# First stage of a decoder step: order of the squares' sums, of group 2's high parts and of the roots

## The chip, the cores and the metric

One Trainium2 chip with eight cores, all of which run the same program on their own data. A core has TensorE (matmul), VectorE, ScalarE, GpSimd and SyncE, each with an instruction stream of its own; they wait for each other on semaphores. In the profile's rows they are called PE, DVE, ACT, POOL and SP (SPq where SyncE only issues a DMA). The time of a run is that of the slowest core, in microseconds (us). Smaller is better.

## What is computed

One inference step of a decoder trunk with two layers, for a prompt of 1024 tokens and, per core, 4 tokens of a sample. The first stage is the input side of layer 0's convolution mixer:

```python
def rmsnorm(x, g):
    xf = x.astype(jnp.float32)
    y = xf * lax.rsqrt(jnp.mean(xf * xf, axis=-1, keepdims=True) + RMS_EPS)
    return (y * g.astype(jnp.float32)).astype(x.dtype)

def conv_mixer(h, state_a, state_b, w_in, wa, ba, lng, lnb, wb, w_out):
    u = h @ w_in                      # h = rmsnorm(x, mix_pre_gain)
    a_val, a_gate, b_gate, c_gate, b_in = jnp.split(u, ...)
    glu = a_val * jax.nn.sigmoid(a_gate)
    apad = jnp.concatenate([state_a.astype(glu.dtype), glu], axis=1)
    a = jax.nn.silu(layernorm(causal_dwconv(apad, wa) + ba, lng, lnb))   # 31 taps
    z = c_gate * b_in
    zpad = jnp.concatenate([state_b.astype(z.dtype), z], axis=1)
    b = b_gate * causal_dwconv(zpad, wb)                                 # 3 taps
    out = jnp.concatenate([a, b], axis=-1) @ w_out
```

Behind it come the output projection, a gated feed-forward layer, latent attention, and the second feed-forward layer.

## The kernel before

Tokens lie along the free axis in three groups of 344, 344 and 340 columns; the 1024 features lie as 8 chunks of 128 partitions. Every product is made in three passes of a split number (high parts times high, high times low, low times high), so a block of 128 output columns is 24 matmuls for a group and 72 for all three. The mixer's input projection has 20 such blocks. `CONV_SEQ` gives their order: A_GATE and A_VAL of channel chunk 0, then of 1, 2, 3, then the C_GATE, B_IN and B_GATE blocks. A block's results lie in one of two sets of three PSUM banks, so block n can start on a group when block n - 2 has been taken out of that bank (the semaphore `taken`).

The root of the mean square is not applied to x. The products are made with x times the gain, and the reciprocal root `x_rstd` (in the place of chunk 0 of x, `c.y[:, 0, :]`, called residual in the rows) is multiplied in afterwards: on the gates by VectorE (`scale_gate`, L860), and on the sigmoids by GpSimd (L736).

Work of the first stage up to block 2, by function (g is the group):
- `high_x` (ScalarE, L651) and `low_x` (VectorE, L868) make the operands' high and low parts, a chunk at a time, eight per group, with a semaphore per two chunks.
- `stream.high` (ScalarE, L319) and `stream.low` (L324) do the same for a weight block: block 0 on VectorE in two halves (L887), blocks 1, 2 and all later ones on GpSimd.
- `first_product(n, g)` (TensorE, L531 to L533) is block n of 0 and 1 for one group; they run group by group.
- `square_x` (ScalarE, L658), `fold_x` (VectorE, L876 and L878, 8 chunks to 4 and to 2), `sum_x` (TensorE, L542, with a matrix of ones), `root_x` (ScalarE, L663) and `invert_x` (VectorE, L882) make `x_rstd`. `square_x(g)` overwrites what `sum_x(g - 1)` reads, so it waits for it.
- `take(n)` (ScalarE, L605 and L608) is the sigmoid of a gate or the copy of another block out of PSUM. GpSimd then multiplies value and sigmoid (L740, into a_prompt, and L741 for the sample, into a_sample).
- `convolve(i)` (VectorE, L801 and L810) runs the 31 taps of channel chunk i. Of chunks 1, 2 and 3 the first 6, 9 and 12 taps (`EARLY_TAPS`) are made elsewhere: the product on ScalarE (L639, L646), the addition on GpSimd (L768).
- `GATES_AT` is a table that says ahead of which tap of VectorE's order `scale_gate` of chunks 1, 2 and 3 stands.
- Before block 16 (`LN_SUMS`), TensorE sums the convolution over channels for the layer norm (L560), which needs all four chunks.

Each engine's order is its program order, written out by hand; nothing is reordered. SyncE issues the loads in the order written: parameters, weights of block 0 and x of group 0 in pieces, block 1, x of group 1, block 2, x of group 2, then states and the further blocks as their buffers come free.

Of the kernel before, what the change touches and what calls it, by code (L numbers as in the profile page):

```python
# [25 lines left out]
GROUPS = 3  # L26
# [348 lines left out]
def front_stage(nc, c, t):  # L375
# [3 lines left out]
    with ExitStack() as ctx:  # L379
# [78 lines left out]

        GATES_AT = {(0, 7): 1, (0, 24): 2, (1, 14): 3}
        LATE_GATES = (2, 3)  # L460
# [52 lines left out]
        def _(pe):  # L513
# [22 lines left out]
            def sum_x(g):  # L536
                pe.wait_ge(constants_set, 3)
                pe.wait_ge(x_folded, 2 * g + 2)
                if g >= 2:
                    pe.wait_ge(x_root_set, g - 1)  # L540
                for k in range(2):
                    mm = pe.matmul(x_total[g % 2][:, 0:c.widths[g]], c.ones[:], first_squares[0][:, k, 0:c.widths[g]], start=(k == 0), stop=(k == 1))  # L542
                mm.then_inc(x_summed, 1)

            for g in range(GROUPS):
                first_product(0, g)
                if g == 1:
                    sum_x(0)
                first_product(1, g)
                if g == 2:  # L550
                    sum_x(1)
                    sum_x(2)

# [20 lines left out]
        def _(act):  # L574
# [73 lines left out]
            def high_x(g, j):  # L648
                act.wait_ge(x_landed[g][j * len(x_landed[g]) // QUARTERS], 16)
                for k in range(j * PER_QUARTER, (j + 1) * PER_QUARTER):  # L650
                    ins = act.activation(c.hi[:, k, c.groups[g]], c.y[:, k, c.groups[g]], ACT.Copy, scale=c.param[:, ROW_MIX_PRE + k:ROW_MIX_PRE + k + 1])  # L651
                ins.then_inc(operand_hi, 1)
# [12 lines left out]
            act.wait_ge(constants_set, 3)  # L665
            act.copy(table_warm[:], c.eps[:, 0:1])
            act.wait_ge(w0_first_landed, 16)
# [13 lines left out]
            root_x(0)  # L681
            stream.high(act, 2)
            for j in range(QUARTERS):
                high_x(2, j)
            square_x(2)
            root_x(1)
# [15 lines left out]
        def _(pool):  # L702
# [24 lines left out]
            pool.memset(zpad[0][:, 0:PAD_B], 0.0).then_inc(pads_set, 1)  # L727
            pool.wait_ge(stream.lo_set, 1)
            for n in range(1, RAW):
                stream.low(pool, n)  # L730
            pool.wait_ge(x_rstd_set, GROUPS)
            pool.memset(apad[:, :, 0:PAD_A], 0.0).then_inc(pads_set, 1)
            for n, (s, i) in enumerate(CONV_SEQ):
                if s == A_GATE:
                    wait_taken(pool, (A_GATE, i))
                    pool.tensor_tensor(sig[i % 2], sig[i % 2], x_rstd, ALU.mult).then_inc(sig_scaled, 1)  # L736
# [50 lines left out]
        def _(dve):  # L787
# [65 lines left out]

            def scale_gate(i):
                n = place[A_GATE, i]
                if i >= 2:
                    dve.wait_ge(glu_done, 2 * (i - 1))
                for g in range(GROUPS):
                    dve.wait_ge(done, done_count(n, g))
                    dve.tensor_tensor(sig[i % 2][:, c.groups[g]], bank[n % 2][g][:, 0:c.widths[g]], x_rstd[:, c.groups[g]], ALU.mult).then_inc(gate_scaled, 1)  # L860
# [33 lines left out]
            low_x(0, 2)  # L894
            low_x(0, 3)
            fold_x(0)
            for j in range(QUARTERS):
                low_x(1, j)
            fold_x(1)
            invert_x(0)  # L900
            for j in range(QUARTERS):
                low_x(2, j)
            fold_x(2)
            invert_x(1)
            invert_x(2)
            dve.wait_ge(x_rstd_set, GROUPS)
            scale_gate(0)
            dve.wait_ge(pads_set, 2)
# [1606 lines left out]
```

## Time and profile before

| | us |
|---|---|
| runs shown, median (lowest to highest) | 1555.13 (1551.32 to 1575.58) |
| profiled execution, its time | 1562.08 |
| profiled execution, span of the slowest core (core 6) | 1560.2 |
| spans of the eight cores | 1541.0 to 1560.2 |

| engine | busy us (share of the span) |
|---|---|
| TensorE | 1453.5 (93%) |
| VectorE | 638.7 (41%) |
| ScalarE | 381.5 (24%) |
| GpSimd | 417.7 (27%) |

The span in 40 slices of 39 us, each digit the busy share in tenths (PEclk: the granted TensorE clock in tenths of full speed):

```profile
PE   5799979899899999999999999999998968888998
DVE  5497986407653131322323132231337553222112
ACT  5235324324440202021120202112033222212001
POOL 1279981513321113131211303122144310001000
PEclk9899998999878899999999999999999988999999
```

The first stage is the first 7 or 8 slices. In them TensorE is not full, and VectorE and GpSimd are at 70 to 90% in slices 3 to 6; behind them TensorE is at 9 nearly everywhere, and the other engines are not. Busy shares over the whole span say little of the first stage; its rows are read from the trace by stretch.

### The profile page before, as it was taken

The numbers are of one execution on the slowest core, as the hardware profiler recorded it, in microseconds if no ns is written. First come the engines' busy times: TensorE is split into PE (matmuls) and PEld (weight loads), VectorE is DVE, ScalarE is ACT, GpSimd is POOL, SyncE is SP. The second block draws the span as 40 slices with busy tenths as digits, with TensorE's granted clock in tenths as the row PEclk, the third lists the DMA queues.
The fourth block names the chain that finished last, engine by engine and source line by source line (L and its number), as shares of the span: only waits on it lengthen the run. The fifth ranks groups of instructions, "written<-read, shape, count | busy, mean of one in ns | idle before, by whom it ended". The sixth has DMA issues, their size and how long they took to land. (4 is left out here: it accounts for less than half of the span.)

```text
span 1560.2 us, 21391 instructions; the slowest of 8 cores (1541.0 to 1560.2 us)
## 1 busy us (share of the span) xinstructions
PE 1453.5 (93%) x9018; PEld 1387.8 (89%) x9018; DVE 638.7 (41%) x964; ACT 381.5 (24%) x600; POOL 417.7 (27%) x221
## 2 busy tenths in 40 slices
PE   5799979899899999999999999999998968888998
PEld 5799878898889999999999999999997856548998
DVE  5497986407653131322323132231337553222112
ACT  5235324324440202021120202112033222212001
POOL 1279981513321113131211303122144310001000
PEclk9899998999878899999999999999999988999999
DMA  6011111240201012020202202021120056109791
GB/s 195 28 39 33 41 42 40 83 134 1 68 28 41 28 55 66 22 77 15 68 28 55 68 28 68 27 56 30 52 68 14 1 181 202 44 0 316 253 295 41
DMA packets 80550, 114.31 MB, mean 73 GB/s; under 512 B 9092, under 2 KB 67208, under 8 KB 75464
## 3 DMA queue, kind: packets, MB, share of 16 engines
q1 hardware_dynamic: 80024, 107.71, 23.1%
q0 software_dynamic: 432, 5.24, 1.0%
q8 instruction: 72, 1.18, 0.3%
q14 instruction: 22, 0.18, 0.0%
HBM read 110.95 MB, written 1.99 MB: 72 GB/s over the span
## 5 line engine op out<-in xcount | busy, mean ns | idle before, releaser
L324 POOL TENSOR_TENSOR w_lo<-w_raw,w_hi 128x1024 fp32r<-128x1024 f32 x81 | 196.5, 2428 | 613.4 <-ACT w_hi L319 613.4
L63 PE MATMUL gate_bank<-operand_hi,w_hi 128*128 128x344 f32 (+1 forms) x560 | 183.1, 327 | 8.9 <-DVE operand_lo L246 3.7
L64 PE MATMUL gate_bank<-operand_lo,w_hi 128*128 128x344 f32 (+1 forms) x560 | 183.0, 327 | 0.0
L65 PE MATMUL gate_bank<-operand_hi,w_lo 128*128 128x344 f32 (+1 forms) x560 | 182.5, 326 | 0.0
L63 PE MATMUL up_bank<-operand_hi,w_hi 128*128 128x344 f32 (+1 forms) x536 | 174.4, 325 | 3.0 <-DVE operand_lo L251 3.0
L64 PE MATMUL up_bank<-operand_lo,w_hi 128*128 128x344 f32 (+1 forms) x536 | 173.9, 324 | 0.0
L65 PE MATMUL up_bank<-operand_hi,w_lo 128*128 128x344 f32 (+1 forms) x536 | 173.5, 324 | 0.0
L1501 DVE TENSOR_TENSOR summed<-summed,down_bank 128x344 f32<-128x344 f32 (+1 forms) x224 | 114.5, 512 | 97.3 <-PE down_bank L65 97.3
L63 PE MATMUL proj<-operand_hi,w_hi 128*128 128x344 f32 (+1 forms) x432 | 141.3, 327 | 9.6 <-POOL w_lo L324 5.4
L64 PE MATMUL proj<-operand_lo,w_hi 128*128 128x344 f32 (+1 forms) x432 | 140.0, 324 | 0.0
L65 PE MATMUL proj<-operand_hi,w_lo 128*128 128x344 f32 (+1 forms) x432 | 139.6, 323 | 0.0
L1381 ACT CAST hidden_hi<-hidden 128x344 fp32r<-128x344 f32 (+1 forms) x66 | 31.6, 479 | 416.9 <-DVE hidden L1483 416.9
L63 PEld LDWEIGHTS gate_bank<-operand_hi,w_hi 128*128 128x128 f32 x560 | 109.4, 195 | 10.8 <-issue 10.6
L810 DVE SCALAR_TENSOR_TENSOR tap_sum<-a_prompt,params,tap_sum 128x1024 f32<-128x1024 f32 x89 | 114.8, 1290 | 3.0
L1483 DVE TENSOR_TENSOR hidden<-up_bank,hidden 128x344 f32<-128x344 f32 (+1 forms) x66 | 34.0, 515 | 190.8 <-PE up_bank L65 189.0
L64 PEld LDWEIGHTS gate_bank<-operand_lo,w_hi 128*128 128x128 f32 x560 | 109.4, 195 | 0.1
L65 PEld LDWEIGHTS gate_bank<-operand_hi,w_lo 128*128 128x128 f32 x560 | 109.5, 196 | 0.0
L63 PEld LDWEIGHTS up_bank<-operand_hi,w_hi 128*128 128x128 f32 x536 | 103.5, 193 | 3.7 <-issue 3.3
L64 PEld LDWEIGHTS up_bank<-operand_lo,w_hi 128*128 128x128 f32 x536 | 103.5, 193 | 0.5
L65 PEld LDWEIGHTS up_bank<-operand_hi,w_lo 128*128 128x128 f32 x536 | 103.5, 193 | 0.0
L63 PEld LDWEIGHTS proj<-operand_hi,w_hi 128*128 128x128 f32 x432 | 83.0, 192 | 12.2 <-POOL w_lo L324 6.6
L319 ACT CAST w_hi<-w_raw 128x1024 fp32r<-128x1024 f32 x81 | 84.3, 1042 | 30.9 <-DMA w_raw<-in_conv_blocks 17.1
(346 smaller groups left out, 2926.9 us busy)
## 6 DMA issues: line engine op xcount, KB each, us to landing
w_raw<-in_conv_blocks SPq DMA_DIRECT2D x27, 512.0 KB, 5.9
w_raw<-in_w_ffn_gate SPq DMA_DIRECT2D x22, 512.0 KB, 4.9
w_raw<-in_w_ffn_up SPq DMA_DIRECT2D x22, 512.0 KB, 4.9
w_raw<-in_w_ffn_down SPq DMA_DIRECT2D x22, 512.0 KB, 3.5
w_gate<-in_own_gate_tiled SPq DMA_DIRECT2D x11, 1024.0 KB, 7.6
w_up<-in_own_up_tiled SPq DMA_DIRECT2D x11, 1024.0 KB, 10.8
w_down<-in_own_down_tiled SPq DMA_DIRECT2D x11, 1024.0 KB, 13.3
summed<-in_w_o_tiled SPq DMA_DIRECT2D x1, 4096.0 KB, 33.8
```

The costliest lines, as they stand in the source:

```text
L63: pe.matmul(out, w_hi(k), x_hi(k), start=(k == 0), stop=False)
L64: pe.matmul(out, w_hi(k), x_lo(k), start=False, stop=False)
L65: mm = pe.matmul(out, w_lo(k), x_hi(k), start=False, stop=(k == chunks - 1))
L319: act.copy(self.c.w_hi[self.slots(n)][:], self.c.raw[r][:]).then_inc(self.hi_set, 1)
L324: pool.tensor_tensor(self.c.w_lo[s][:], self.c.raw[r][:], self.c.w_hi[s][:].bitcast(F32), ALU.subtract).then_inc(self.lo_set, 1)
L810: dve.scalar_tensor_tensor(out=out, in0=apad[:, i, w:w + SEQ], scalar=wcol, in1=before, op0=ALU.mult, op1=ALU.add).then_inc(tap, 1)
L1381: act.copy(hid_hi[:, f % 2, c.groups[g]], hidden[:, c.groups[g]]).then_inc(hid_hi_set, 1)
L1483: dve.tensor_tensor(hidden[:, c.groups[g]], up_bank[g][:, 0:c.widths[g]], hidden[:, c.groups[g]], ALU.mult).then_inc(hidden_set, 1)
L1501: dve.tensor_tensor(out, out, part, ALU.add).then_inc(down_added, 1)
```

## The change

The diff:

```diff
-        GATES_AT = {(0, 7): 1, (0, 24): 2, (1, 14): 3}
+        GATES_AT = {(0, 6): 1, (0, 22): 2, (1, 12): 3}
@@ TensorE
             for g in range(GROUPS):
                 first_product(0, g)
-                if g == 1:
-                    sum_x(0)
                 first_product(1, g)
-                if g == 2:
-                    sum_x(1)
-                    sum_x(2)
+                sum_x(g)
@@ ScalarE
-            act.copy(table_warm[:], c.eps[:, 0:1])
+            act.activation(table_warm[:], c.eps[:, 0:1], ACT.Sqrt)
@@
             square_x(1)
             root_x(0)
-            stream.high(act, 2)
             for j in range(QUARTERS):
                 high_x(2, j)
+            stream.high(act, 2)
             square_x(2)
             root_x(1)
             root_x(2)
@@ GpSimd
-            pool.wait_ge(stream.lo_set, 1)
-            for n in range(1, RAW):
-                stream.low(pool, n)
-            pool.wait_ge(x_rstd_set, GROUPS)
+            pool.wait_ge(stream.lo_set, 2)
+            stream.low(pool, 2)
+            pool.wait_ge(x_summed, GROUPS)
             pool.memset(apad[:, :, 0:PAD_A], 0.0).then_inc(pads_set, 1)
             for n, (s, i) in enumerate(CONV_SEQ):
-                if s == A_GATE:
+                if (s, i) == (A_GATE, 0):
+                    for g in range(GROUPS):
+                        pool.wait_ge(taken, g + 1)
+                        ins = pool.tensor_tensor(sig[0][:, c.groups[g]], sig[0][:, c.groups[g]], x_rstd[:, c.groups[g]], ALU.mult)
+                    ins.then_inc(sig_scaled, 1)
+                elif s == A_GATE:
                     wait_taken(pool, (A_GATE, i))
                     pool.tensor_tensor(sig[i % 2], sig[i % 2], x_rstd, ALU.mult).then_inc(sig_scaled, 1)
@@ VectorE
-            def scale_gate(i):
+            def scale_gate(i, only=None):
                 n = place[A_GATE, i]
                 if i >= 2:
                     dve.wait_ge(glu_done, 2 * (i - 1))
-                for g in range(GROUPS):
+                for g in range(GROUPS) if only is None else (only,):
@@
             low_x(0, 3)
+            stream.low(dve, 1)
             fold_x(0)
             for j in range(QUARTERS):
                 low_x(1, j)
             fold_x(1)
-            invert_x(0)
             for j in range(QUARTERS):
                 low_x(2, j)
-            fold_x(2)
-            invert_x(1)
-            invert_x(2)
-            dve.wait_ge(x_rstd_set, GROUPS)
-            scale_gate(0)
+            for g in range(GROUPS):
+                if g == 2:
+                    fold_x(2)
+                invert_x(g)
+                dve.wait_ge(x_rstd_set, g + 1)
+                scale_gate(0, g)
```

Every group's sum of squares now stands behind the group's two products. ScalarE's first table load is asked for by a root, and the high parts of group 2 stand ahead of the high part of weight block 2. The low part of block 1 is made on VectorE, that of block 2 stays on GpSimd. VectorE inverts and scales gate 0 group by group, with the fold of group 2 behind the gates of groups 0 and 1. GpSimd scales the first sigmoid in three pieces. The gates of chunks 1, 2 and 3 stand one, two and two taps further ahead. `EARLY_TAPS` and everything behind it is as it was.

VectorE's order between the folds of group 1 and the taps, as a difference (a_prompt holds the squares here; L868 is low_x, L882 the reciprocal, L860 the gate, L876 and L878 the fold):

```order
 L878 TENSOR_TENSOR a_prompt<-a_prompt 128x688
+L868 SCALAR_TENSOR_TENSOR operand_lo<-residual,params,operand_hi 128x340 x8
 L882 RECIPROCAL residual<-residual 128x344
-L868 SCALAR_TENSOR_TENSOR operand_lo<-residual,params,operand_hi 128x340 x8
+L860 TENSOR_TENSOR gates<-proj,residual 128x344
+L882 RECIPROCAL residual<-residual 128x344
+L860 TENSOR_TENSOR gates<-proj,residual 128x344
 L876 TENSOR_TENSOR a_prompt<-a_prompt 128x4x340
 L878 TENSOR_TENSOR a_prompt<-a_prompt 128x2x340
-L882 RECIPROCAL residual<-residual 128x344
 L882 RECIPROCAL residual<-residual 128x340
```

The low parts of group 2 moved ahead of the first reciprocal, and two reciprocals with their gates ahead of the fold of group 2.

ScalarE's order of before, from the high part of block 1 on:

```order
L319 CAST w_hi<-w_raw 128x1024
L658 ACTIVATE a_prompt<-residual 128x1376 x2
L651 ACTIVATE operand_hi<-residual,params 128x344 x8
L658 ACTIVATE a_prompt<-residual 128x1376 x2
L663 ACT_TABLE_LOAD
L663 ACTIVATE residual<-tap_sum,rms_and_layer_eps 128x344
L319 CAST w_hi<-w_raw 128x1024
L651 ACTIVATE operand_hi<-residual,params 128x340 x8
L658 ACTIVATE a_prompt<-residual 128x4x340 x2
```

And the same place after the change, where the functions stand four lines further up:

```order
L319 CAST w_hi<-w_raw 128x1024
L654 ACTIVATE a_prompt<-residual 128x1376 x2
L647 ACTIVATE operand_hi<-residual,params 128x344 x8
L654 ACTIVATE a_prompt<-residual 128x1376 x2
L659 ACTIVATE residual<-tap_sum,rms_and_layer_eps 128x344
L647 ACTIVATE operand_hi<-residual,params 128x340 x8
L319 CAST w_hi<-w_raw 128x1024
L654 ACTIVATE a_prompt<-residual 128x4x340 x2
```

The table load ahead of the first root is gone, and the cast of block 2 changed places with the eight high parts of group 2.

## Rows read from the trace of the kernel before

**Rows 1.** Windows of core 6: stretch, length, busy time (count) by engine, PEclk, DMA share, GB/s

```profile
core 6: us, PE busy (x) PEld busy (x) DVE busy (x) ACT busy (x) POOL busy (x), PEclk, DMA share, GB/s
160.00:210.00 50.00, 44.81 (x273) 43.98 (x272) 42.43 (x32) 18.18 (x25) 48.06 (x35) 0.97 0.14 32
...
440.00:480.00 40.00, 36.27 (x190) 35.30 (x189) 16.47 (x24) 16.53 (x24) 9.58 (x5) 0.76 0.19 53
...
167.00:181.00 14.00, 13.10 (x74) 12.83 (x73) 13.63 (x11) 5.33 (x7) 13.24 (x13) 0.88 0.19 40
```

**Rows 2.** TensorE's waits, 0 to 420 us: waiting, releaser, us in total, times, longest

```profile
PE proj L531 <- DVE operand_lo L868: 15.7, 2, 10.7
PE tap_sum L560 <- DVE summed L920: 9.9, 1, 9.9
PE proj L63 <- POOL w_lo L324: 5.4, 4, 2.6
```

**Rows 3.** Timeline of TensorE: start, us, line, out<-in, count [idle before <-releaser]

```profile
17.79 0.42 PE L531 MATMUL proj<-operand_hi,w_hi 128*128 128x344 f32 x1 [0.35 <-POOL w_lo L324]
...
25.46 1.32 PE L542 MATMUL tap_sum<-a_prompt,ones_sb 128*128 128x344 f32 x4
...
35.63 0.62 PE L531 MATMUL proj<-operand_hi,w_hi 128*128 128x340 f32 x1 [5.08 <-DVE operand_lo L868]
...
51.98 2.60 PE L542 MATMUL tap_sum<-a_prompt,ones_sb 128*128 128x340 f32 x4 [5.21 <-issue]
58.69 0.62 PE L63 MATMUL proj<-operand_hi,w_hi 128*128 128x344 f32 x1 [4.11 <-ACT gates L605]
...
166.30 0.42 PE L63 MATMUL proj<-operand_hi,w_hi 128*128 128x344 f32 x1 [2.65 <-POOL w_lo L324]
```

**Rows 4.** Timeline of ScalarE, 26 to 55 us

```profile
26.82 2.60 ACT L658 ACTIVATE a_prompt<-residual 128x1376 f32<-128x1376 f32 x2 [4.67 <-PE tap_sum L542]
29.44 1.28 ACT L663 ACT_TABLE_LOAD   x1
...
32.11 3.87 ACT L651 ACTIVATE operand_hi<-residual,params 128x340 fp32r<-128x340 f32 x8
...
54.62 0.54 ACT L663 ACTIVATE residual<-tap_sum,rms_and_layer_eps 128x340 f32<-128x340 f32 x1 [4.82 <-PE tap_sum L542]
```

**Rows 5.** Timeline of VectorE, 29 to 67 us

```profile
29.45 1.59 DVE L876 TENSOR_TENSOR a_prompt<-a_prompt 128x1376 f32<-128x1376 f32 x1 [5.32 <-ACT a_prompt L658]
...
34.08 4.31 DVE L868 SCALAR_TENSOR_TENSOR operand_lo<-residual,params,operand_hi 128x340 fp32r<-128x340 f32 x8
...
55.20 2.28 DVE L882 RECIPROCAL residual<-residual 128x340 f32<-128x340 f32 x1 [1.11 <-ACT residual L663]
...
66.81 1.35 DVE L801 TENSOR_SCALAR tap_sum<-a_prompt,params 128x1024 f32<-128x1024 f32 x1 [7.95 <-POOL a_sample L741]
```

**Rows 6.** Loads of x (line 477): issue durations, first and last start, time to landing

```profile
L477 SPq DMA_DIRECT2D residual<-in_x_turned x8: 433/672/2450, 1.7 to 11.0; - x8
...
DMA to landing us min/median/max: 6.5/9.8/14.2
```

**Rows 7.** Timelines of GpSimd and VectorE around 261 us, an overlap of both

```profile
260.54 2.41 POOL L324 TENSOR_TENSOR w_lo<-w_raw,w_hi 128x1024 fp32r<-128x1024 f32 x1
...
261.88 2.52 DVE L935 TENSOR_TENSOR summed<-summed,a_prompt 128x1376 f32<-128x1376 f32 x1
```

**Rows 8.** Timeline of VectorE: gate 2, the first tap of chunk 1, the sample's taps

```profile
99.68 1.35 DVE L860 TENSOR_TENSOR gates<-proj,residual 128x344 f32<-128x344 f32 x3
...
111.64 3.31 DVE L810 SCALAR_TENSOR_TENSOR tap_sum<-a_prompt,params,summed 128x1024 f32<-128x1024 f32 x1 [1.48 <-POOL summed L768]
...
155.91 0.67 DVE L815 TENSOR_REDUCE summed<-summed 128x16 f32<-128x496 f32 x1 [8.03 <-POOL summed L749]
```

**Rows 9.** Timeline of GpSimd: its scaling of sigmoid 2

```profile
101.63 2.42 POOL L736 TENSOR_TENSOR gates<-gates,residual 128x1028 f32<-128x1028 f32 x1 [4.59 <-ACT gates L605]
```

**Rows 10.** Timeline of TensorE: last matmuls of blocks 4 and 6

```profile
95.11 0.32 PE L65 MATMUL proj<-operand_hi,w_lo 128*128 128x340 f32 x1
...
117.68 0.32 PE L65 MATMUL proj<-operand_hi,w_lo 128*128 128x340 f32 x1
```

## Prediction

> **What bounds the kernel now.** I read the spans of the cores first: 1541.0 to 1560.2 us, so every core does the same work and none waits for another. The busy shares by window say where an engine is full: GpSimd has 48.06 us of work in the 50 us from 160 to 210, TensorE 44.81 [rows 1]. Then TensorE's waits of the first 420 us by releaser [rows 2]: 15.7 us for the low parts of x (10.7 of it at the start, which the change leaves alone), 9.9 us in front of the layer-norm sums, which VectorE's convolution taps release, and 5.4 us for low parts of weights that GpSimd makes. These and the first stage's holes in TensorE's timeline [rows 3] are what can be gained: 5.08 us before group 2, 5.21 between the second and the third sum of squares, 4.11 before block 2. From 66.81 us on [rows 5] VectorE runs taps nearly without a break, and where it waits (8.03 us at 155.91, 1.48 at 111.64 [rows 8]) it waits for GpSimd. So the stage ends on this chain: x high and low, sum of squares, root, reciprocal, gate, GLU on GpSimd, 97 taps on VectorE, GpSimd's early sums and scalings between them. TensorE is ahead of it, by 9.9 us at the layer-norm sums. Behind these sums VectorE, ScalarE and TensorE hand over to each other and then TensorE is the bound, so a chain that is earlier there ends earlier by as much.
>
> **The change, part by part.** I follow the times on this core.
>
> Block 1's low weights go from GpSimd to VectorE, which is idle there. Before, TensorE had waited 0.35 us for them and gone on at 17.79 [rows 3]; now it goes on at 17.4.
>
> sum_x(0) moves ahead of product (0, 1). A block of three groups lasts 11.3 us (two blocks between 95.11 and 117.68 [rows 10]), so one product 3.8. Product (1, 0) ends at 21.2, and the four passes of the sum (1.32 us [rows 3]) at 22.5. Before, they ended at 26.8. ScalarE waited for exactly this sum [rows 4]: its squares of group 1 (2.60) now take 22.5 to 25.1. VectorE folds them: 1.59 [rows 5] and, at half the columns, some 0.9, to 27.6.
>
> ScalarE's next rows: root_x(0) without a table load. The load of 1.28 us [rows 4] is gone from the order of its instructions, because the first load already fetches the set of the root. Then high_x(2) (3.87 us) before the weights: 25.6 to 29.5. It can, if x is there: the last of these loads is issued at 11.0 and the slowest landing takes 14.2 [rows 6], so 25.2. That is a cover of 0.4 us only. The weights' high part (1.0) ends at 30.5. None of this is on the path, as VectorE is busy with the fold until 27.6; if the table load stayed, it would cost nothing here.
>
> VectorE makes the low parts of group 2 from 27.6 on: eight in 4.31 us [rows 5], of which some 0.3 is a first instruction that stood behind GpSimd. They would end at 31.6. But GpSimd starts block 2's low weights at 30.5, in the middle of them. What an overlap costs is in [rows 7]: GpSimd's instruction runs from 260.54 to 262.95, VectorE's, with two inputs in SBUF, is recorded from 261.88 and takes 2.52 us where 128x1376 takes 1.59 [rows 5]. It ended 1.45 us after GpSimd's did: it stood still until then. Here the last two of the eight would stand until 33.0 and end at 34.0. Between 0 (GpSimd yields to a stream of VectorE instructions) and 2.4 (it does not) I take 2.4, since the row shows the latter. The Trainium skill says it more strictly, in "SBUF — State Buffer", section "SBUF: two separate sides": the port pair that VectorE and GpSimd share is a lock held for the whole instruction, and the other blocks fully. By that rule the sum is the one below; without it, it would be 2.4 us better. It speaks against putting GpSimd's cast where the change puts it.
>
> Then, on VectorE: reciprocal of group 0 (2.3 [rows 5]) to 36.3, its gate (a third of 1.35 [rows 8]) to 36.8, the same of group 1 to 39.6, and only now fold_x(2), to 42.1. Meanwhile TensorE has done (0, 1) and (1, 1) by 30.1, sum_x(1) by 31.4, (0, 2) by 35.1 (its last quarter waits for the low parts of 34.0) and (1, 2) by 38.9. ScalarE has squared group 2 by 34.0 and taken root 1 by 34.5, both before VectorE asks. sum_x(2) starts at 42.1 after 3.2 us of idle TensorE. At full clock such a sum is out after 1.36 us (25.46 to ScalarE's 26.82 [rows 3, 4]), at half clock after 2.64 (51.98 to 54.62). The half clock (1.2 instead of 2.4 GHz) followed idle stretches of 5.21, 4.11 and, at 166.30, of 2.65 us, after which 167 to 181 has a mean of 0.88 [rows 1, 3]. My 3.2 is longer than the last of these, so I take 2.64, with 1.36 as the other bound. Root 2 starts at 44.7, reciprocal 45.3 to 47.6, gate to 48.1. Before, the reciprocal of group 2 began at 55.20, and the three gates ended at 58.9.
>
> From the last gate to the first tap it was 7.9 us before (58.9 to 66.81 [rows 5]). GpSimd's scaling of the whole sigmoid (2.42 [rows 9]) is now three pieces, of which one, some 0.9, is left behind the last sigmoid. So 6.4 to 6.6, and the taps start at 54.7: 12.1 us earlier. Bounds of a piece are a third and a half of 2.42, so 0.8 to 1.2. Block 2 starts behind the first sigmoid, which needs root 2 and a table load of 1.28: 47.2 in place of 58.69, 11.5 us earlier.
>
> GATES_AT: gate 2 comes two taps earlier in VectorE's order. A tap is 1.32 us (24 of them and one gate lie between 66.81 and 99.68), so 2.64. GpSimd stood idle 4.59 us for this gate [rows 9] and is full afterwards. VectorE's stops at 111.64 and 155.91, and TensorE's 5.4 us for low weights, follow GpSimd. So these 2.6 us are carried through. Does the gate find its product? Block 4 ended at 95.4 [rows 10], now at 83.9; the gate stands at 99.68 - 12.1 - 2.6 = 85.0. Block 6 ends at 106.5 and gate 3 comes at about 107 to 108. Both hold, with 1 us of cover; without it VectorE would wait in its own order. TensorE's 9.9 us before the sums stay.
>
> Sum: 12.1 + 2.6 = 14.7 us. This execution has a span of 1560.2 us and a time of 1562.1; it goes to 1545.5 and 1547.4. The median of the runs shown is 1555.1, and is taken to 1540.4.
>
> **The rivals.** (1) The sum as it stands, 13.5 to 16 us: 45 in 100.
> (2) The two costs that I took at their bad ends are not there: GpSimd's cast does not stop VectorE (2.4), or TensorE keeps its clock for sum_x(2) (1.3). Gain 16 to 18.4 us, 1537 to 1539. For it: nothing in the profile shows GpSimd cutting into a running series. 22 in 100.
> (3) The gates find no product: TensorE's block 4 ends 1.1 us ahead of gate 2 in my sum, and block 2 starts 0.6 us less early than the taps. Or x of group 2 lands later on some core. Then the 2.6 us or part of them are lost: gain 9 to 13.5, 1542 to 1546. 18 in 100.
> (4) The stage gains but the end gets less: the slowest core spends other stretches at a lower clock, as here at 440 to 480 (0.76 [rows 1]). Gain 0 to 9, 1546 to 1555. 9 in 100.
> (5) Slower than before: TensorE does not get its clock back in block 2. At half clock a block takes up to 22.6 instead of 11.3 us, and gates 1 to 3 wait in VectorE's order for blocks 2, 4 and 6. With 1.1 us of cover and 14.7 gained, it decides from 15.8 / 11.3 = 1.4 blocks, some 32 us at 1.2 GHz; four blocks would end 29 us above the time of now. For it the mean of 0.76 from 440 to 480, against it that the stage's windows after its waits have 0.97 and, with a wait of 2.65 us just ahead, 0.88 [rows 1]: the low clock ended within microseconds each time. 3 in 100.
> (6) More than 2%: it needs 31 us, which is more than all holes of the first 66 us that the change touches. 3 in 100.
>
> **How the numbers follow.** Predicted: 1540.5 us. The range takes in cases 1 to 3 and the scatter of the runs shown, of which the two lower ones lie at 1551.3 and 1555.1: 1551.3 less 18.4 is 1533, with 2 us for a clock that is kept elsewhere 1531; upwards 1555.1 less 9 is 1546, and the profiled time of case 1 is 1547.4, so 1549. About 2% is what a measurement of this kernel can tell from no change, here 31 us. Faster by over 2% is case 6: 0.03. Slower by over 2% is a part of case 5, and a disturbed measurement: 0.03. Within 2%: 0.94.
>
> **What would show each step.** sum_x(0) at 21 and sum_x(1) at about 30 us on TensorE, with no idle stretch before the end of (1, 2) except one below 1 us. ScalarE without a load at its first root. VectorE's low parts of group 2 longer than 4.3 us, with one instruction of over 2 us beside GpSimd's cast: else case 2. sum_x(2) at 42, 2.6 us long. First tap at 54.7. GpSimd's wait before gate 2 at about 87 instead of 101.63; VectorE's stop of 155.91 at about 141. A VectorE wait for TensorE at a gate says case 3. The prediction fails if TensorE's end of the stage moves by much less than VectorE's first tap does, or if the sums of squares are not what group 2 waited for.

## The result and the profile after

The changed kernel takes 1546.13 us (median of 11 runs, 1538.28 to 1686.09) beside 1553.21 us for the kernel before on the same chip (11 runs, 1551.32 to 1688.6). The ratio is 0.994 with a 95% interval of 0.9913 to 0.9966: 9.3 us faster (5.3 to 13.5), where 14.7 were forecast. Some executions of either kernel are disturbed on a whole die (three of the 11 before, two of the 11 after, 1575.6 us and above); they are in the medians and not in the ratio. The profiled execution has a span of 1546.6 us against 1560.2 before, 13.6 less.

The page's slices of 39 us for the changed kernel, as in the part on the profile before, without ScalarE's (PEclk is again the granted clock in tenths):

```profile
PE   7899979999889999999999999999998968888998
DVE  6797896207653232241323224131347454212112
POOL 0489942413230303122130312213134310000000
PEclk9899878799999999999999999999999979989999
```

TensorE's first slice is at 7 instead of 5, GpSimd's first at 0 instead of 1, and VectorE's convolution ends a piece earlier. New are the 8, 7, 8 and 7 in PEclk from the fifth slice on. Not every core has them, as the spans and mean clocks show (four of the eight):

```profile
core 0: 1529.1 us, clock 0.973
...
core 3: 1546.6 us, clock 0.954
core 4: 1542.5 us, clock 0.958
...
core 7: 1529.3 us, clock 0.973
```

TensorE's waits of the first 420 us on core 3, the slowest, in the form of [rows 2]:

```profile
PE proj L531 <- DVE operand_lo L868: 10.6, 1, 10.6
PE tap_sum L556 <- DVE summed L921: 8.2, 1, 8.2
...
PE proj L63 <- POOL w_lo L324: 2.8, 2, 2.4
```

The wait for low parts of x went from 15.7 to 10.6 us (only the one at the start is left), that for low weights from 5.4 to 2.8, that ahead of the layer-norm sums from 9.9 to 8.2. TensorE's timeline on the same core, beside [rows 3]:

```profile
20.85 1.32 PE L542 MATMUL tap_sum<-a_prompt,ones_sb 128*128 128x344 f32 x4
...
29.57 1.32 PE L542 MATMUL tap_sum<-a_prompt,ones_sb 128*128 128x344 f32 x4
41.37 2.60 PE L542 MATMUL tap_sum<-a_prompt,ones_sb 128*128 128x340 f32 x4 [3.02 <-issue]
46.50 0.62 PE L63 MATMUL proj<-operand_hi,w_hi 128*128 128x344 f32 x1 [2.53 <-ACT gates L601]
```

The first sum of squares starts at 20.85 instead of 25.46, the third at 41.37 instead of 51.98, block 2 at 46.50 instead of 58.69. The hole of 5.08 us ahead of group 2 is gone.

The third sum takes 2.60 us on this core, as before. It does not on the others. On all eight cores it stands behind 2.96 to 3.04 us of idle TensorE, and it takes 1.38 us on six of them, 1.89 on core 1 and 2.60 only here. Core 0:

```profile
41.39 1.38 PE L542 MATMUL tap_sum<-a_prompt,ones_sb 128*128 128x340 f32 x4 [3.01 <-issue]
```

From 41 to 43 us the granted clock is 0.50 on core 3, 0.82 on core 1 and 1.00 on the other six, where it falls only behind the sum. In the kernel before, with 5.21 us of idle time, the sum took 2.60 us or 2.61 on all eight cores. ScalarE, beside [rows 4]:

```profile
22.21 2.60 ACT L654 ACTIVATE a_prompt<-residual 128x1376 f32<-128x1376 f32 x2 [0.35 <-PE tap_sum L542]
24.71 0.53 ACT L659 ACTIVATE residual<-tap_sum,rms_and_layer_eps 128x344 f32<-128x344 f32 x1
25.14 3.87 ACT L647 ACTIVATE operand_hi<-residual,params 128x340 fp32r<-128x340 f32 x8
28.90 1.05 ACT L319 CAST w_hi<-w_raw 128x1024 fp32r<-128x1024 f32 x1
...
44.01 0.55 ACT L659 ACTIVATE residual<-tap_sum,rms_and_layer_eps 128x340 f32<-128x340 f32 x1 [10.06 <-PE tap_sum L542]
```

VectorE, beside [rows 5] and [rows 8]:

```profile
27.27 6.09 DVE L868 SCALAR_TENSOR_TENSOR operand_lo<-residual,params,operand_hi 128x340 fp32r<-128x340 f32 x8
...
44.59 2.28 DVE L882 RECIPROCAL residual<-residual 128x340 f32<-128x340 f32 x1 [3.32 <-ACT residual L659]
...
54.09 1.35 DVE L801 TENSOR_SCALAR tap_sum<-a_prompt,params 128x1024 f32<-128x1024 f32 x1 [6.68 <-POOL a_sample L741]
...
84.30 1.35 DVE L860 TENSOR_TENSOR gates<-proj,residual 128x344 f32<-128x344 f32 x3
...
140.19 0.67 DVE L815 TENSOR_REDUCE summed<-summed 128x16 f32<-128x496 f32 x1 [7.68 <-POOL summed L749]
```

And GpSimd, beside [rows 9]:

```profile
30.10 2.40 POOL L324 TENSOR_TENSOR w_lo<-w_raw,w_hi 128x1024 fp32r<-128x1024 f32 x1 [29.05 <-ACT w_hi L319]
...
86.25 2.42 POOL L736 TENSOR_TENSOR gates<-gates,residual 128x1028 f32<-128x1028 f32 x1 [2.20 <-ACT gates L601]
```

Eight low parts take 6.09 us instead of 4.31, and GpSimd's cast at 30.10 lies inside them. It ends at 32.50, and VectorE's series 0.86 us later. The first tap is at 54.09, the sample's taps at 140.19 instead of 155.91.

The run gained less than the stage. Two windows tables show where some of it went, of core 3 and of core 0 of the same execution (columns as in [rows 1]):

```profile
170.00:216.00 46.00, 44.86 (x256) 44.56 (x254) 38.48 (x29) 12.67 (x21) 35.77 (x24) 0.81 0.14 35
...
295.00:328.00 33.00, 33.00 (x190) 33.00 (x189) 0.25 (x1) 8.96 (x14) 14.19 (x6) 0.81 0.76 223
450.00:900.00 450.00, 449.98 (x2869) 448.87 (x2870) 136.86 (x272) 74.27 (x118) 95.28 (x40) 1.00 0.19 49
```

```profile
170.00:216.00 46.00, 40.31 (x256) 39.76 (x254) 38.34 (x29) 11.84 (x19) 38.51 (x32) 0.98 0.16 37
...
295.00:328.00 33.00, 33.00 (x213) 33.00 (x212) 0.00 (x0) 7.15 (x14) 7.16 (x3) 1.00 0.44 142
450.00:900.00 450.00, 450.00 (x2871) 448.84 (x2870) 134.72 (x272) 72.28 (x116) 91.54 (x39) 1.00 0.16 46
```

From 170 to 216 us both cores do the same 256 matmuls; at 0.81 they take 44.86 us instead of 40.31. Most of it is hidden, because the convolution's chain on VectorE is the bound. From 295 to 328 nothing hides it: 190 matmuls instead of 213 in 33 us. Behind that both run alike. Core 3 ends 17.5 us after core 0. Not all of that is the clock, since the cores of a run without any such stretch end 9 to 12 us apart too; the four cores with it end 11.3 us later on average than the four without (1542.8 and 1531.5).

The hidden part is not free. Its price is in VectorE's last operation ahead of the layer-norm sums (L921) and in GpSimd's cast beside it, on core 3 and then on core 0:

```profile
220.38 2.60 DVE L921 TENSOR_TENSOR summed<-summed 128x1028 f32<-128x1028 f32 x1
219.55 2.34 POOL L324 TENSOR_TENSOR w_lo<-w_raw,w_hi 128x1024 fp32r<-128x1024 f32 x1
```

```profile
219.29 1.22 DVE L921 TENSOR_TENSOR summed<-summed 128x1028 f32<-128x1028 f32 x1
```

On core 0 the cast had started at 215.38 and was long over. With the lower clock it comes 4 us later and falls on L921. All four low-clock cores have L921 at 2.54 to 2.60 us, the other four at 1.22, and from the sample's taps to the layer-norm sums they need 82.9 us instead of 81.6.

How the gain arrives at the core's end, from these rows on all eight cores (mean and extremes before, then after):

| | before | after | gain |
|---|---|---|---|
| first tap | 66.6 (65.6 to 67.4) | 53.3 (52.8 to 54.1) | 13.3 |
| the sample's taps | 155.7 (154.7 to 156.5) | 139.4 (138.9 to 140.2) | 16.3 |
| layer-norm sums (TensorE's first) | 237.2 (236.2 to 238.1) | 221.7 (220.5 to 223.0) | 15.5 |
| end, cores at a clock of 0.966 or more | 1545.9 (6 cores) | 1531.5 (4 cores) | 14.4 |
| end, slowest core | 1560.2 | 1546.6 | 13.6 |

Of the nine runs after the change that the ratio uses, five have two or four cores with a mean clock below 0.962 (in four runs two, in the profiled one four), and their times are 1545.5 to 1552.9 us. The four runs without such a core are at 1538.3, 1540.5, 1541.1 and 1541.3.

### The profile page after: what moved, and what is told of

The parts are those of the page before. It is cut to its first block and busy times, and to the rows that moved or that the text cites. A ratio compares the mean times of both kernels' runs of the same rounds, so it can differ in the third digit from the quotient of the medians.

```text
span 1546.6 us, 21394 instructions; the slowest of 8 cores (1529.1 to 1546.6 us)
## 1 busy us (share of the span) xinstructions
PE 1449.0 (94%) x9018; PEld 1384.9 (90%) x9018; DVE 641.6 (41%) x965; ACT 380.4 (25%) x599; POOL 414.9 (27%) x222
## 3 DMA queue, kind: packets, MB, share of 16 engines
q8 instruction: 72, 1.18, 0.3%
## 5 line engine op out<-in xcount | busy, mean ns | idle before, releaser
L63 PE MATMUL proj<-operand_hi,w_hi 128*128 128x344 f32 (+1 forms) x432 | 145.4, 337 | 5.4 <-POOL w_lo L324 2.8
L64 PE MATMUL proj<-operand_lo,w_hi 128*128 128x344 f32 (+1 forms) x432 | 143.9, 333 | 0.0
L65 PE MATMUL proj<-operand_hi,w_lo 128*128 128x344 f32 (+1 forms) x432 | 143.6, 332 | 0.0
L63 PEld LDWEIGHTS proj<-operand_hi,w_hi 128*128 128x128 f32 x432 | 87.6, 203 | 7.5 <-issue 3.7
```

Of the source, the lines that this page charges most:

```text
L63: pe.matmul(out, w_hi(k), x_hi(k), start=(k == 0), stop=False)
L64: pe.matmul(out, w_hi(k), x_lo(k), start=False, stop=False)
L65: mm = pe.matmul(out, w_lo(k), x_hi(k), start=False, stop=(k == chunks - 1))
```

## The experiments

Two theories on why 9 and not 15 us reach the result. **A**: the stage gives what was forecast, and stretches at a granted clock of 0.81, which come and go with either kernel, lie in the times. **B**: the change brings them, for instance by fuller engines in the first 50 us. And a question within the sum: which of the edits gives the 12.1 us of the start, and what does GpSimd's cast cost. The kernels of a group ran on one chip; each is named by what differs. "Undisturbed cores" are the spans with a mean clock of at least 0.966 (my limit), taken out of all of a kernel's runs below 1620 us, and the time is their mean. There are 9 to 32 such spans per kernel, and the standard error of a mean is 0.7 to 1.5 us, so a difference of two means of less than some 2 us is not shown by them. "First tap" and "sample's taps" are the starts of these VectorE rows, as means over the eight profiled cores.

### The two kernels again

The kernel before, unchanged.

> The kernel before, unchanged, for the spans and clocks of every core in every run. Theory A (the stage gains about 15 us on every core, and the rest of the difference to the smaller measured gain is a stretch of lower TensorE clock on two cores of some runs, which comes whatever the kernel): some of these runs too have a pair of cores at a mean clock near 0.955 and 10 to 15 us longer than the others; the undisturbed cores are at 1541 to 1550, first tap at 66 to 67 us. Rival B (the denser start of the changed kernel calls the low clock): no run of this kernel has such a pair, or clearly fewer than the changed kernel's. Rival C (the gain is lost behind the stage): the undisturbed cores of both kernels are less than 12 us apart.

1578.61 us against 1576.23 of the same kernel, ratio 1.0012 (0.9983 to 1.0041). All its 13 runs below 1620 us have cores below 0.962. So the low clock comes without the change.

The changed kernel, unchanged.

> The changed kernel, unchanged, beside the kernel before on the same chip. Theory A: undisturbed cores at 1528 to 1539, median 1531, so 14 to 15 us below those of the kernel before; pairs at a mean clock near 0.955 about as often as there; first tap at 53 to 54. Rival B: such pairs in half of the runs, and none in the kernel before. Rival C: less than 12 us between the undisturbed cores.

1561.27 us (8 runs) beside 1576.23, 15.0 less by the medians of all runs; no interval stands on record for it. On this chip one die is at about 0.94 nearly always, in both kernels. Undisturbed cores: 1532.5 against 1545.1.

A third time, on another chip, beside the next group.

> The changed kernel once more, beside the kernel before, as the reference of the three that follow. Theory A (about 15 us on every core, and what the first comparison lacked came from stretches at a granted clock of 0.81 in some runs): the time is 13 to 17 us below the kernel before, the cores whose mean clock is above 0.966 in both are 15 to 16 us apart. Rival B (the change calls these stretches): fewer than 11 us.

1557.65 us, ratio 0.9882 (0.981 to 0.9954), undisturbed cores 1531.1 against 1545.5. So the three comparisons give 9.3, 15.0 and 18.7 us (1.18% of 1582.97; 7.3 to 30.1 by the interval) on the slowest core, while undisturbed cores gain 12.6 and 14.4 in the latter two: the wide scatter is the slowest core's. Theory A had expected somewhat more on undisturbed cores, 14 to 16 us, and the 12.6 are not far from the 12 below which a loss behind the stage (rival C) would have been the reading.

On these two chips every run of both kernels below 1620 us has cores below 0.962, and the changed kernel has rather fewer of them: 4.3 of 8 against 5.4 on the first, 6.3 against 7.1 on the second. B, that the change brings the low clock, is refuted there. It is not settled for the chip of the first comparison, where five of nine runs of the changed kernel have such cores and the eight runs before that the ratio uses lie at 1551.3 to 1555.1, well below the 1562.1 of the profiled execution that had a pair of them.

### The edits one by one

The intervals of the ratios are 1.0 to 2.3% wide here, more than most edits are worth, so the edits are told apart by the traces.

**Only the place of the sums.** The kernel before with one edit:

```diff
                 first_product(0, g)
-                if g == 1:
-                    sum_x(0)
                 first_product(1, g)
-                if g == 2:
-                    sum_x(1)
-                    sum_x(2)
+                sum_x(g)
```

> The kernel before with one edit: TensorE's sum_x(g) behind the two products of group g. Theory (the place of sum_x(0) and sum_x(1) is what held everything, and the other edits of the start are hidden or cancel): with the table load and block 2's cast still ahead of group 2's high parts, the low parts end at about 35 us, the last fold at 37.5, the last sum at 39.7 to 41, three reciprocals by 44, first tap at 53.2, so as early as in the changed kernel; layer-norm sums 13.6 us ahead of the kernel before, and the run too. Rival (the parts of the change add up): the table load 1.3, the cast 1.0 and the gates by group each delay the chain, so the first tap is at 56 to 57.

First tap 52.9 (52.6 to 53.2), as early as with all edits (53.3, and 53.0 on the same chip). Sample's taps 142.0. The third sum stands directly behind the products here and takes 1.30 us on all eight cores. Ratio 0.9888 (0.979 to 0.9985), undisturbed cores 1530.7.

**All but the place of the sums.** The changed kernel with the sums where they had been, the same edit backwards.

> The changed kernel with one edit undone: sum_x(0) between the products of group 1, sum_x(1) and sum_x(2) behind those of group 2. Theory (the sums' place is the change's gain at the start): the second sum is not out before 42 us, its root at 45, the last fold at 50, the last sum at half clock until 53, first tap at 63, 9 to 10 us later than in the changed kernel and only 3 to 4 us ahead of the kernel before; the run 9 to 10 us above the changed kernel's. Rival (the other edits carry half of it): first tap at 58 to 60.

First tap 65.4, against 66.6 in the kernel before; ratio 1.0003 (0.9938 to 1.0067), undisturbed cores 1545.0 against 1545.9. The rest of the change, without the sums' move, is worth 1.2 us at the first tap, where 3 to 4 were expected. With the new gates it is 4.2 us at the sample's taps (151.5 against 155.7) and 4.1 at the layer-norm sums (233.1 against 237.2). At the end only 0.9 us of this can be seen, with a standard error of 1.3. Here a chain that was earlier did not end the run earlier by as much, and the traces do not show why. Why the first tap moves so little is read from TensorE's timeline on its core 3:

```profile
42.20 1.32 PE L542 MATMUL tap_sum<-a_prompt,ones_sb 128*128 128x344 f32 x4
51.92 2.60 PE L542 MATMUL tap_sum<-a_prompt,ones_sb 128*128 128x340 f32 x4 [8.41 <-issue]
```

The second sum waits in TensorE's order until 42.20 (29.57 in the changed kernel). Root, reciprocal and gate of group 1 wait for it, and VectorE's fold of group 2 stands behind that gate, so the third sum comes 9.7 us after the second. "Group by group" on VectorE needs sums that come group by group.

**Sums and gates.** The kernel before with the sums' edit and the new `GATES_AT`.

> The kernel before with two edits: sum_x(g) behind the products of group g, and the new table of gates. Theory: together they give all that the change gives, first tap at 53.2, the sample's taps at 139 to 140, the run level with the changed kernel within 1 us. Rival: 3 us or more slower than the changed kernel.

First tap 53.5, sample's taps 140.0, layer-norm sums 221.6 (221.7 with the whole change); ratio 0.9885 (0.9821 to 0.9949), undisturbed cores 1529.6. These two edits give the whole change, as far as the stage and the end can tell.

**The changed kernel with the old gates.**

```diff
-        GATES_AT = {(0, 6): 1, (0, 22): 2, (1, 12): 3}
+        GATES_AT = {(0, 7): 1, (0, 24): 2, (1, 14): 3}
```

> The changed kernel with the table of gates of before, (0, 7), (0, 24), (1, 14). Theory: the first tap stays at 52 to 54 us, but gate 2 comes 2.6 us later, GpSimd's chain with it, VectorE's stop for the sample's taps ends 2.6 us later than in the changed kernel (at 142 to 143) and the layer-norm sums and the run are 2.6 us later. Rival (the gates' place is worth nothing, since they wait for TensorE): less than 1 us.

From the first tap to the sample's taps it is 88.6 us (140.9 - 52.3), against 86.1 in the changed kernel and 89.1 before: the gates give 2.5 to 3.0 us, 2.6 was the sum. From the kernel with only the sums' edit to the one with sums and gates it is 2.6 too (89.1 and 86.5). At the end the ratio of 0.9976 (0.9926 to 1.0025) would say some 15 us worse than the changed kernel (0.9882), far more than these 2.5 us. Undisturbed cores are at 1532.4 against 1531.1, which fits 2.5 us as well as no difference. That low-clock cores make up the rest of the ratio is likely and not shown.

### The cast inside the low parts

**GpSimd's cast behind VectorE's low parts.** In the changed kernel:

```diff
             pool.wait_ge(stream.lo_set, 2)
+            pool.wait_ge(operand_lo, QUARTERS * GROUPS)
             stream.low(pool, 2)
```

> The changed kernel, in which GpSimd starts block 2's low weights only when VectorE has made all low parts of x. Theory (the shared ports: VectorE stood still behind GpSimd's cast): the eight low parts of group 2 take 4.0 instead of 6.09 us, all that follows on VectorE is 2.1 earlier, sum_x(2) starts after about 1 us of idle TensorE and takes 1.3 instead of 2.6, so the first tap is at 50.7 instead of 54.1, and the end of the stage and the run 3.4 us earlier than the changed kernel. Rival 1 (the sum's half clock is there anyway): first tap at 52.0, 2.1 us gained. Rival 2 (the long row is VectorE's own): low parts still 6 us, nothing gained.

The eight low parts take 3.96 us instead of 6.09, so the cast costs VectorE 2.1. But the first tap is at 51.6, only 1.3 us earlier than 52.9 on the same chip, not 3.4. Two things are missing. The 1.3 us of a third sum at half clock were not there to be gained: in the changed kernel on this chip that sum already takes 1.38 us on seven cores and 1.58 on the last. And VectorE gives back part of its 2.1 us, waiting for ScalarE's root of group 1 (core 1):

```profile
34.81 2.30 DVE L883 RECIPROCAL residual<-residual 128x344 f32<-128x344 f32 x1 [1.14 <-ACT residual L659]
```

This wait is 1.14 or 1.15 us on cores 0 to 5 and 0.60 and 0.63 on cores 6 and 7; in the changed kernel there is none. The root waits for TensorE's second sum, and TensorE is busy for all of the 14 us from 25 to 39 at a granted clock of 0.82 to 0.89. Its third sum follows the products with no idle time on cores 6 and 7 (39.64 and 39.69) and 0.44 to 0.76 us behind them on the others. So at this clock TensorE's own products come up as a bound that 1.3 to 1.7 us of idle time had hidden.

**The same cast, and VectorE is not stopped.** GpSimd does not always get in. In the profiled execution of the third measurement of the changed kernel it did on seven cores. On core 1 of it VectorE's low parts run through, and it is GpSimd's cast that is 1 us longer (3.40 instead of 2.40):

```profile
26.98 3.95 DVE L868 SCALAR_TENSOR_TENSOR operand_lo<-residual,params,operand_hi 128x340 fp32r<-128x340 f32 x8
29.80 3.40 POOL L324 TENSOR_TENSOR w_lo<-w_raw,w_hi 128x1024 fp32r<-128x1024 f32 x1 [28.74 <-ACT w_hi L319]
```

Where it does not stop them the cast starts 2.82 or 2.83 us behind the first low part, and 2.81 to 2.85 us behind it where it does, so the start times do not tell the two cases apart. Over the four profiled executions with this order (three of the changed kernel, one with the old gates) VectorE is stopped on 29 of 32 cores. The other three have their first taps at 50.3 to 50.5 us where their neighbours have 51.8 to 54.4. Within one execution this shows what the stop is worth: 2.1 us, and the half clock of the third sum where it would have come.

**The table load put back.**

```diff
-            act.activation(table_warm[:], c.eps[:, 0:1], ACT.Sqrt)
+            act.copy(table_warm[:], c.eps[:, 0:1])
```

> The changed kernel with the old warming copy, so that the table load of 1.28 us stands ahead of ScalarE's first root again. Theory (the load is hidden, and what group 2's low parts lose is lost to GpSimd's cast): the cast of block 2 ends 1.3 us later, at 31.2, when VectorE has made all eight low parts; they take 4.0 to 4.5 instead of 6.1 us, and the first tap is 1 to 2 us EARLIER than in the changed kernel, at 51 to 52 where that has 53 to 54. Rival (a table load on the chain costs its time): first tap 1.3 us later, at 54.5 to 55.

A kernel with one more instruction on ScalarE is faster in this stage: first tap 51.2 against 53.0 to 53.3. Part of this is the third sum, which takes 1.38 us on all eight cores here and 1.38 to 2.61 in the changed kernel on this chip. Undisturbed cores are at 1529.6 against 1531.1, too close to tell apart at the end. The kernel's timelines on core 2, ScalarE, VectorE and GpSimd:

```profile
25.60 1.28 ACT L659 ACT_TABLE_LOAD   x1
26.89 0.55 ACT L659 ACTIVATE residual<-tap_sum,rms_and_layer_eps 128x344 f32<-128x344 f32 x1
27.34 3.87 ACT L647 ACTIVATE operand_hi<-residual,params 128x340 fp32r<-128x340 f32 x8
31.11 1.04 ACT L319 CAST w_hi<-w_raw 128x1024 fp32r<-128x1024 f32 x1
```

```profile
28.42 3.96 DVE L868 SCALAR_TENSOR_TENSOR operand_lo<-residual,params,operand_hi 128x340 fp32r<-128x340 f32 x8 [0.30 <-ACT operand_hi L647]
```

```profile
32.30 2.41 POOL L324 TENSOR_TENSOR w_lo<-w_raw,w_hi 128x1024 fp32r<-128x1024 f32 x1 [31.25 <-ACT w_hi L319]
```

The load pushes ScalarE's cast to 31.11 and GpSimd's to 32.30. VectorE's low parts end at 32.38, so almost nothing of them is left to be stopped; they take 3.95 or 3.96 us on all eight cores. Of the load itself VectorE sees 0.3 us, its wait for the first high part. The Trainium skill ("ScalarE: Activation LUTs", section "What ACT_TABLE_LOAD costs") counts some 1.38 us of drain on top of a load; here the next ACTIVATE starts 1.29 us after the load's start, which the load alone fills.

**The cast of block 2 ahead of the high parts.** The changed kernel with ScalarE's old order:

```diff
+            stream.high(act, 2)
             for j in range(QUARTERS):
                 high_x(2, j)
-            stream.high(act, 2)
```

> The changed kernel with block 2's cast ahead of group 2's high parts on ScalarE, as before. Theory (shared ports): GpSimd's low weights run from 26.2 to 28.6 and stop VectorE's fold of group 1 or the first low part by 1.3 us in place of 2.1 in the middle of the low parts, so the first tap is 0.5 to 1 us earlier than in the changed kernel. Rival (the high parts of group 2 are what VectorE needs first): first tap 1 us later.

A miss: first tap 53.2, no earlier than in the changed kernel. GpSimd's cast runs from 25.83 to 28.24 on core 2, and VectorE's timeline there shows what it met:

```profile
25.96 3.01 DVE L878 TENSOR_TENSOR a_prompt<-a_prompt 128x688 f32<-128x688 f32 x1
28.89 3.94 DVE L868 SCALAR_TENSOR_TENSOR operand_lo<-residual,params,operand_hi 128x340 fp32r<-128x340 f32 x8
```

The low parts are free, but the second fold takes 3.01 us instead of 0.88. The same 2.1 us are paid one operation earlier. Ratio 0.9944 (0.9828 to 1.0059), undisturbed cores 1531.4.

### A faster version

**The fold of group 2 before the first gate, GpSimd's cast behind it.** In the changed kernel:

```diff
+            invert_x(0)
+            fold_x(2)
             for g in range(GROUPS):
-                if g == 2:
-                    fold_x(2)
-                invert_x(g)
+                if g:
+                    invert_x(g)
                 dve.wait_ge(x_rstd_set, g + 1)
@@ GpSimd
             pool.wait_ge(stream.lo_set, 2)
+            pool.wait_ge(x_folded, 2 * GROUPS)
             stream.low(pool, 2)
```

> As late_cast, with the cast held until the last fold, and VectorE folds group 2 behind the first reciprocal, ahead of the gates of groups 0 and 1. Theory (VectorE's order is what held the last sum of squares back): fold_x(2) at 33.6 to 36.0, sum_x(2) directly behind product (1, 2) at 38.2 and at full clock, root 2 at 39.5, first tap at 49.5, block 2 at 41.9: 4.6 us earlier than the changed kernel, and the run too, undisturbed cores at 1526 to 1527. Rival (the taps and GpSimd are what bounds the stage and shift less than the start): first tap at 49.5 but layer-norm sums less than 3 us earlier.

First tap 51.5 instead of the expected 49.5. VectorE did its part: on core 6 the last fold ends at 35.97. TensorE was not there, as the window shows (columns as in [rows 1]):

```profile
25.00:39.00 14.00, 14.00 (x79) 13.48 (x78) 13.25 (x16) 7.35 (x12) 2.38 (x1) 0.83 0.14 47
```

It is busy for the whole 14 us at a granted clock of 0.83, and its third sum starts at 39.05 with no idle time ahead. Undisturbed cores 1530.2, against 1532.5 on the same chip.

**The same with gate 2 at tap 21.**

```diff
-        GATES_AT = {(0, 6): 1, (0, 22): 2, (1, 12): 3}
+        GATES_AT = {(0, 6): 1, (0, 21): 2, (1, 12): 3}
```

> early_fold with gate 2 another tap ahead, at (0, 21). Theory: where TensorE is not below its clock in the first 40 us, the last sum stands directly behind product (1, 2) at 38.2, first tap at 49.5 to 50.5; gate 2 takes another 1.3 us off GpSimd's chain if block 4 is done, so the sample's taps are 4.5 to 5.5 us ahead of the changed kernel (134 to 135 where that has 139.6), and the run 4 to 5 us. Rival (TensorE is the bound of the first 40 us now): first tap 50.5 to 52, sample's taps at 136 to 137, the run 2 to 3 us below the changed kernel.

First tap 49.9 (48.7 to 52.3), sample's taps 134.7 against 139.1 for the changed kernel on this chip. TensorE's third sum and block 2 on core 1, the earliest core:

```profile
37.26 1.30 PE L542 MATMUL tap_sum<-a_prompt,ones_sb 128*128 128x340 f32 x4
41.09 0.39 PE L63 MATMUL proj<-operand_hi,w_hi 128*128 128x344 f32 x1 [2.53 <-ACT gates L601]
```

At full clock the sum stands directly behind the products, on all eight cores, and takes 1.30 us. Undisturbed cores: 1527.5 us (32 spans, standard error 0.7), against 1531.1 for the changed kernel (12 spans, 1.3) and 1545.9 for the kernel before, both on this chip. Its lowest run, 1533.99, is the lowest of all kernels; its median of 1562.2 holds low-clock cores in 13 of 14 runs and shows no gain over the changed kernel's. The 3.6 us (standard error 1.5) are thus seen on cores, not on the metric.

## Why the prediction was right, and where not

**Right in the first 50 us.** sum_x(0) was forecast at 21.2 and stands at 20.85, sum_x(1) at about 30 and 29.57, the third at 42.1 and 41.37, block 2 at 47.2 and 46.50, first tap 54.7 and 54.09. Two small terms of that chain were off: TensorE's last quarter of (0, 2) was to wait for the stopped low parts, but no idle row stands there; and the lock costs 2.1, not 2.4 us.

**Right on one bad end, and on the other for one core.** GpSimd does cut into a running series of VectorE (6.09 against 3.96 us with the cast elsewhere, as the lock of the Trainium skill's "SBUF — State Buffer", section "SBUF: two separate sides", has it). The third sum was priced at 2.64 us, at half clock. That is so on core 3 (2.60), whose profile is the one that is compared with the sum. Six of the eight cores kept the clock through the same 3 us of idle time (1.38). This is the second half of rival 2, held at 22 in 100, and it came true on them. It is most of why the first tap gained 13.3 us as a mean and not 12.1, and the sample's taps 16.3 and not 14.7. That the undisturbed cores end 14.4 us earlier, next to the 14.7 of the sum, is partly luck: the stage gained 1.6 us more, and 1.9 us of it did not reach the end.

**Right on the gates.** 2.5 to 3.0 us for 2.6, and gate 2 at 84.30 for 85.0. No core of the profiled execution waits for TensorE at gate 2 or 3; rival 3's mechanism falls, though the measured 9.3 us lie in the range that it was given (9 to 13.5).

**A wrong reading of the ScalarE edits.** The step said that the removed table load lies on no path and would cost nothing if it stayed. Its removal makes the first tap 1.8 to 2.1 us later: it brings GpSimd's cast forward into VectorE's low parts. I had priced the cast's stop nearly right and the load right, and had not joined them: with the load the cast starts at 32.3 and not at 30.1, when the low parts are done.

**The step that failed** is the last, the sum's way to the metric. "A chain that is earlier there ends earlier by as much" holds on a core only roughly. On the cores without a low clock it is 16.2 us at the layer-norm sums and 14.4 at the end (12.6 and 14.4 in the other two comparisons), and of the 4.1 us of the kernel without the sums' move only 0.9 are seen at the end. And the time is that of the slowest of eight. In five of nine runs two or four cores had a low mean clock, and the slowest core was one of them; the profiled one of these shows stretches at 0.81 behind the convolution, where nothing hides them. These five runs are on average at 1548.1 us. The four runs without such a core are at 1540.3, which is 12.7 us under the mean of the kernel before (1552.9). That was rival 4, held at 9 in 100 for a gain of 0 to 9 us; its mechanism was right and stood in [rows 1] (0.76 from 440 to 480 on the slowest core of before), its weight was too low: the slowest core of the profile before was such a core. Why the runs before took less of it in this comparison than those after (their lowest, 1551.3, is 1.9 us under the median; that of after 7.9) isn't settled: no clocks are on record for them.

The forecast of 1540.5 us also started 1.9 us too high, from the median of three runs (1555.1), where the comparison has 1553.2. Its range of 1531 to 1549 took in the measured 1546.13 mostly by its width.

## What to carry to other kernels

Ask of every instruction that is taken away on an engine off the path what will start earlier because of it, and on whose port: here the removal of a load of 1.28 us cost 2 us at the first tap. When an order becomes "group by group", the earliest producer must be moved first: the move of TensorE's sums alone gave the whole start, and the other edits of the start gave 1.2 us without it and nothing on top of it. A number read on the slowest core can be the odd one out; read it on all eight, as with the third sum here. With eight cores, forecast the undisturbed core and the slowest one apart, since a clock that differs between cores can hide a third of a gain of 1%.

## What the runs showed of the hardware

- Stretches at a granted clock of 0.81 come on pairs of cores (2 and 3, 4 and 5 in the profile after; 6 and 7 in that of before). In the profile after they make one period of about 160 us (169 to 330 us) with two short falls to 0.50 in it, and in that of before one of 159 us; the clock records of the two cores of a pair agree in its length within 0.1 us. On the chip of the second comparison one die had a low clock nearly always, there in many pieces of 4 to 86 us, and the other die had a few of 15 us. On the chip of the third comparison the periods are 159 to 166 us. The Trainium skill ("TensorE: Matmul & The Clock Gate", section "Seeing it yourself") has a limiter at 13/16 for a whole die as long as three of its cores run dense matmuls; here eight cores run them for 450 us at 1.00, and where 0.81 comes in these two profiles, half of a die has it.
- It costs most where TensorE is the bound: 295 to 328 us lost 23 of 213 matmuls. The 4.5 us of work more from 170 to 216 moved no tap, but shifted a GpSimd cast onto VectorE's L921, which made the layer-norm sums 1.3 us later.
- About 3.0 us of idle TensorE did not fix the clock of what followed: in one execution the sum behind it ran in 1.38 us on six cores, 1.89 on one and 2.60 on one. Behind 5.21 us it took 2.60 or 2.61 on all eight, behind 1.23 to 1.27 us 1.38 on all eight.
- GpSimd's cast costs VectorE 2.1 us where it stops operations with two inputs in SBUF: in the low parts 6.09 against 3.96, at the fold 3.01 against 0.88. On 3 of 32 cores VectorE's series ran through and the cast took 3.40 us instead of 2.40.
